# Gated-delta stage: convolution, squares and roots in groups of four tiles behind the slots, heads unrolled, the solver's load ahead of the next weights

**Profiler page.** How to read it: one execution, slowest core, us unless ns; L and a number is a source line. 1 busy time by engine, 2 the same in 40 slices (tenths; PEclk the granted TensorE clock), 3 DMA queues, 4 the chain that set the end, 5 groups by cost and what they waited for, 6 DMA issues and landing times.

```text
span 3593.8 us, 50545 instructions
## 1 busy us (share of the span) xinstructions
PE 3298.9 (92%) x20868; PEld 2917.2 (81%) x20868; DVE 1424.7 (40%) x2171; ACT 473.2 (13%) x810; POOL 126.4 (4%) x89
## 2 busy tenths in 40 slices
PE   6899998899999999898994986999988999999999
PEld 4787787688888777787883875778877999999999
DVE  5457533443220233302045582152012555555443
ACT  2114310000000222210013001222000000000000
POOL 0013200000000000010000000000000000000000
PEclk8999999899989999999996998999999999999999
DMA  9754367565554322233430514213442444444443
GB/s 410 301 223 184 136 263 299 225 241 226 228 230 160 121 93 93 94 143 117 161 141 0 176 47 152 94 56 152 153 167 101 165 166 171 174 166 158 176 167 130
DMA packets 50892, 598.47 MB, mean 167 GB/s; under 512 B 9511, under 2 KB 12086, under 8 KB 13278
## 3 DMA queue, kind: packets, MB, share of 16 engines
q1 hardware_dynamic: 50782, 596.88, 43.6%
HBM read 593.70 MB, written 3.16 MB: 166 GB/s over the span
## 4 chain that ended last, share of the span: by engine, by line
PE 74%; DVE 10%; DMA 9%; DVEq 2%; issue 2%; ACT 2%; SPq 1%; ACTq 0%; POOLq 0%; POOL 0%
PE bank L261 27%; PE bank L1967 22%; PE bank L273 13%; DMA ring<-in_t_mod 9%; DVE E L313 3%; DVE W L1584 2%; PE bank L285 2%; DVE W L1586 1%; PE bank L1981 1%; PE aux L1198 1%; PE bank L351 1%; PE aux L1153 1%; DVE arena L1422 1%; DVE arena L313 1%; PE aux L833 0%
## 5 line engine op out<-in xcount | busy, mean ns | idle before, releaser
L261 PE MATMUL bank<-hT,ring 128*128 128x256 f32 x3328 | 732.6, 384 | 13.4 <-DVE hT L486 8.9
L261 PEld LDWEIGHTS bank<-hT,ring 128*128 128x128 f32 x3328 | 640.4, 193 | 103.2 <-issue 15.1
L261 PE MATMUL bank<-arena,ring 128*128 128x256 f32 x3072 | 686.3, 387 | 25.7 <-DVE arena L1885 10.1
L261 PEld LDWEIGHTS bank<-arena,ring 128*128 128x128 f32 x3072 | 597.5, 195 | 111.5 <-issue 28.1
L273 PE MATMUL bank<-hT,ring 128*128 128x256 f32 x2304 | 535.3, 386 | 43.2 <-DMA ring<-in_t_ga 43.2
L273 PEld LDWEIGHTS bank<-hT,ring 128*128 128x128 f32 x2304 | 432.5, 192 | 118.7 <-issue 64.2
L1967 PE MATMUL bank<-arena,ring 128*128 128x128 f32 x3440 | 396.4, 275 | 0.0
L1967 PEld LDWEIGHTS bank<-arena,ring 128*128 128x128 f32 x3440 | 390.2, 192 | 0.0
L1967 PE MATMUL bank<-hT,ring 128*128 128x128 f32 x1680 | 197.9, 275 | 0.0
L1967 PEld LDWEIGHTS bank<-hT,ring 128*128 128x128 f32 x1680 | 192.8, 192 | 0.1
L313 DVE SCALAR_TENSOR_TENSOR E<-ring,c_act,E 128x512 f32<-128x512 f32 x240 | 180.3, 751 | 18.5 <-issue 0.6
(11 more groups left out here) (379 smaller groups left out, 2827.2 us busy)
## 6 DMA issues: line engine op xcount, KB each, us to landing
ring<-in_t_mod SPq DMA_DIRECT2D x64, 2048.0 KB, 15.3
ring<-in_t_gu SPq DMA_DIRECT2D x44, 2048.0 KB, 7.9
ring<-in_t_out SPq DMA_DIRECT2D x16, 2048.0 KB, 8.0
ring<-in_t_zs SPq DMA_DIRECT2D x16, 2048.0 KB, 7.9
ring<-in_t_down SPq DMA_DIRECT2D x16, 2048.0 KB, 7.4
ring<-in_t_gdn SPq DMA_DIRECT2D x12, 2048.0 KB, 7.8
ring<-in_t_u SPq DMA_DIRECT2D x8, 2048.0 KB, 8.2
ring<-in_t_z SPq DMA_DIRECT2D x8, 2048.0 KB, 8.4
```

Source lines behind the costliest of these rows:

```text
L261: last = nc.tensor.matmul(bank[s][:, T * f:T * f + T], w[:, j, P * f:P * f + P], act[:, j, :], start=j == 0, stop=j == kd - 1)
```

**Timings so far.**

- time, median of three (lowest to highest): 3592.44 us (3591.48 to 3595.39)
- the profiled execution, its span: 3595.81 us, 3593.8 us
- granted TensorE clock, mean: 0.95 of full speed
- TensorE busy; VectorE; ScalarE: 3298.9 us (92%); 1424.7 (40%); 473.2 (13%)
- `gdn` and `za` on TensorE: about 1649 to 1870 us; a slot is drained every 13.8 us
- `gdn`'s loads, median from issue to landing: 7.8 us, 2 MB each
- the solver on VectorE: 1990.7 to 2168.3 us

**Reference program.**

```python
def _l2norm(x):
    return x * lax.rsqrt(jnp.sum(x * x, axis=-1, keepdims=True) + RMS_EPS)

def _causal_short_conv(u, w):              # K = 4 taps
    up = jnp.pad(u, ((0, 0), (K - 1, 0), (0, 0)))
    y = up[:, 0:T] * w[0]
    for j in range(1, K):
        y = y + up[:, j:j + T] * w[j]
    return jax.nn.silu(y)

def _gated_deltanet(q, k, v, z, beta_logit, a_logit, conv_w, a_log, dt_bias, o_norm_w):
    qkv = _causal_short_conv(jnp.concatenate([q, k, v], axis=-1), conv_w)
    q, k, v = ...                          # heads
    q, k = _l2norm(q), _l2norm(k)
    beta = jax.nn.sigmoid(beta_logit)
    g = -jnp.exp(a_log) * jax.nn.softplus(a_logit + dt_bias)
    o = _chunk_gated_delta_rule(q, k, v, g, beta)
    return _rmsnorm(o, o_norm_w) * jax.nn.silu(z)

def _chunk_gated_delta_rule(q, k, v, g, beta):
    g = jnp.cumsum(g.reshape(B, H, N, C), axis=-1)
    decay = jnp.where(incl, jnp.exp(g[..., :, None] - g[..., None, :]), 0.0)
    L = jnp.where(strict, jnp.einsum('bhnik,bhnjk->bhnij', k * beta, k) * decay, 0.0)
    wu = lax.linalg.triangular_solve(eye + L, rhs, left_side=True, lower=True)
    A = jnp.where(incl, jnp.einsum('bhnik,bhnjk->bhnij', q, k) * decay, 0.0)
    ...                                    # scan over the chunks
```

**Modification.** Its parts, all in the gated-delta branch:

- `gdn`'s twelve slots are unrolled on TensorE and ScalarE (`dense_slot` is the body of `dense` for one slot), and work is put behind single slots: the gates behind slot 1, the sums behind 3 and 4, squares behind 5, 7 and 8, the heads' products behind 9, 10 and 11.
- The convolution runs in six groups of four tiles, each as soon as its two slots are drained, from two buffers of four tiles; silu, squares, roots and reciprocals follow by group. The v groups (4 and 5) have only silu and come after the heads on VectorE.
- The decay matrices of all heads are made at once (`dve_decay`, one exponential), with the gates and the triangle already multiplied into `LT`. The heads' loop is unrolled, reads q and k where they lie instead of from staged copies, and uses four banks in turn.
- The sync engine issues the solver's load ahead of `qb`'s weights.

The diff, cut to its core (removed functions stand above):

```diff
-        raw = arena[:, 0:6144].rearrange("p (j n) -> p j n", n=T)
+        raw = [tiles(B(0, 1024 * k, 1024)) for k in range(2)]
+        squares = [B(0, 2048 + 1024 * k, 1024) for k in range(2)]
+        roots = [B(1, 1024 * k, 1024) for k in range(2)]
...
-        Gb, betab = B(0, 0, 2048), B(0, 2048, 2048)
-        wide = [B(5, 0, 2048), B(5, 2048, 2048)]
-        EGb = B(1, 0, 2048)
+        Gb, betab = B(5, 0, 2048), B(5, 2048, 2048)
+        decay = Gb
+        wide = [B(4, 0, 2048), B(4, 2048, 2048)]
+        EGb = B(3, 2048, 2048)
...
+        def act_raw(act, s):
+
+            i, k = s // 4, s % 4
+            b = product_ready(act, "gdn", i, k)
+            if s >= 4:
+                act.wait_ge(conv_ready, s // 2 - 1)
+            nc.scalar.copy(raw[s // 2 % 2][:, 2 * (s % 2):2 * (s % 2) + 2, :],
+                           bank[b][:].rearrange("p (f n) -> p f n", f=2)).then_inc(slot_free[b], 1)
...
+        def dve_conv(dve, it):
...
+            n = BASE["gdn"] + 2 * it + 1
+            dve.wait_ge(slot_free[(n - 1) % RING], (n - 1) // RING + 2)
+            dve.wait_ge(slot_free[n % RING], n // RING + 2)
...
+            x = raw[it % 2]
+            for k in range(4):
+                v.tensor_scalar(conv[:, 4 * it + k, :], x[:, k, :], cw[:, 4 * it + k, 3:4], None, ALU.mult)
+            for tap in range(3):
+                back = 3 - tap
+                dve.drain()
...
+                    to = conv[:, 4 * it + k, back:T]
+                    v.scalar_tensor_tensor(to, x[:, k, 0:T - back], cw[:, 4 * it + k, tap:tap + 1], to, ALU.mult, ALU.add)
             dve.drain().then_inc(conv_ready, 1)
...
+        def act_conv(act, it):
+            act.wait_ge(conv_ready, it + 1)
+            x = conv[:, 4 * it:4 * it + 4, :]
+            last = nc.scalar.activation(x, x, ACT.Silu)
+            if it < 4:
+                act.drain()
+                if it >= 2:
+                    act.wait_ge(hms_ready, 2 * it - 2)
+                last = nc.scalar.activation(tiles(squares[it % 2]), x, ACT.Square)
+                last.then_inc(hsq_ready, 1)
+            else:
+                last.then_inc(v_ready, 1)
...
+        def pe_qk_squares(pe, it):
+
+            pe.wait_ge(hsq_ready, it + 1)
+            for i in (2 * it, 2 * it + 1):
+                if i >= 4:
+                    pe.wait_ge(hms_kept, i - 3)
+                nc.tensor.matmul(A(i % 4), ones[:], squares[it % 2][:, 512 * (i % 2):512 * (i % 2) + 512],
+                                 start=True, stop=True).then_inc(hms_ready, 1)
...
+        def act_qk_roots(act, it):
+            if it >= 2:
+                act.wait_ge(qk_ready, it - 1)
+            for i in (2 * it, 2 * it + 1):
+                act.wait_ge(hms_ready, i + 1)
+                nc.scalar.activation(roots[it % 2][:, 512 * (i % 2):512 * (i % 2) + 512], A(i % 4), ACT.Sqrt,
+                                     bias=eps[:]).then_inc(hms_kept, 1)
+
+        def dve_qk(dve, it):
+            v = nc.vector
+            for i in (2 * it, 2 * it + 1):
+                dve.wait_ge(hms_kept, i + 1)
+                x = roots[it % 2][:, 512 * (i % 2):512 * (i % 2) + 512]
+                v.reciprocal(x, x)
+            dve.drain()
+            x = conv[:, 4 * it:4 * it + 4, :]
+            v.tensor_tensor(x, x, tiles(roots[it % 2]), ALU.mult)
+            dve.drain().then_inc(qk_ready, 1)
...
+        def pe_beta_wide(pe, k):
             pe.wait_ge(cum_kept, 1)
-
-            for k, rhs in ((0, cst("cum")), (1, ident)):
-                if k:
...
+        def act_beta_exps(act):
...
+        def act_decay(act):
+            act.wait_ge(diff_ready, 1)
+            nc.scalar.activation(decay, decay, ACT.Exp).then_inc(decay_ready, 1)
...
+        def dve_decay(dve):
+
+            v = nc.vector
+            for h in range(GH):
+                for f in range(TT):
+                    x = Gb[:, T * h + P * f:T * h + P * f + P]
+                    v.scalar_tensor_tensor(x, x, gcum[:, f, h:h + 1], cst("decay_neg"), ALU.subtract, ALU.add)
+            dve.drain().then_inc(diff_ready, 1)
...
+            for c in range(2):
+                r = slice(CH * c, CH * c + CH)
+
+                def own(x):
+                    return x[r].rearrange("p (a n) -> p a n", n=P)[:, :, CH * c:CH * c + CH]
+
+                to = LT[r].rearrange("p h t n -> p (h t) n")
+                v.tensor_tensor(to, own(decay), own(betab), ALU.mult)
+            dve.drain()
+            for c in range(2):
+                r = slice(CH * c, CH * c + CH)
+                to = LT[r].rearrange("p h t n -> p (h t) n")
+                v.tensor_tensor(to, to, rep(cst("strict")[r], GH * TT), ALU.mult)
+            dve.drain()
...
+        def pe_heads(pe, heads):
+            pe.wait_ge(qk_ready, 4)
+            for h in heads:
+                if h >= 4:
+                    pe.wait_ge(head_done, h - 3)
+                q, k = conv[:, h, :], conv[:, 8 + h, :]
...
-                    nc.tensor.matmul(A(0, P * f, P), kh[:, r], kh[:, r], start=True, stop=True)
+                    nc.tensor.matmul(A(h % 4, P * f, P), k[:, r], k[:, r], start=True, stop=True)
...
-                    last = nc.tensor.matmul(A(1, P * f, P), kh[:, r], qh[:, r], start=True, stop=True)
+                    last = nc.tensor.matmul(A(h % 4, T + P * f, P), k[:, r], q[:, r], start=True, stop=True)
                 last.then_inc(kk_ready, 1)
 
         def dve_heads(dve):
             v = nc.vector
...
+            for h in range(GH):
                 dve.wait_ge(kk_ready, h + 1)
...
+                v.scalar_tensor_tensor(at_all[:, h, :, :].rearrange("p t n -> p (t n)"), A(h % 4, T, T), SCALE,
+                                       decay[:, T * h:T * h + T], ALU.mult, ALU.mult)
                 for c in range(2):
                     r = slice(CH * c, CH * c + CH)
-                    v.tensor_tensor(LT[r, ds(h, 1), :, :].rearrange("p o t n -> p (o t) n"), prod[r, :, CH * c:CH * c + CH],
-                                    rep(cst("strict")[r], TT), ALU.mult)
+                    kk = A(h % 4, 0, T)[r].rearrange("p (t n) -> p t n", t=TT)[:, :, CH * c:CH * c + CH]
+                    v.tensor_tensor(LT[r, h, :, :], kk, LT[r, h, :, :], ALU.mult)
                 dve.drain().then_inc(head_done, 1)
+            q = B(2, 0, 2048)
+            v.scalar_tensor_tensor(q, q, SCALE, EGb, ALU.mult, ALU.mult)
+            dve.drain().then_inc(head_done, 1)
...
-            sp.wait_ge(head_done, GH + 1)
+            sp.wait_ge(head_done, GH)
...
-            for name in ("zc", "zs", "o", "gdn", "za", "qb"):
+            for name in ("zc", "zs", "o", "gdn", "za"):
                 stream(sp, name, tiles_of(name))
             sp_solve(sp)
+            stream(sp, "qb", tiles_of("qb"))
             stream(sp, "kb", tiles_of("kb"))
             stream(sp, "vb", tiles_of("vb"))
             sp_solved(sp)
...
-            dense(pe, "gdn", hT, ready=(h_ready, 12))
+            for s in range(COUNT["gdn"]):
+                dense_slot(pe, "gdn", s // 4, s % 4, hT, ready=(h_ready, 12) if s == 0 else None)
+                if s == 1:
+                    pe_beta(pe)
+                if s == 3:
+                    pe_beta_cum(pe)
+                    pe_beta_wide(pe, 0)
+                if s == 4:
+                    pe_beta_wide(pe, 1)
+                if s == 5:
+
+                    pe.wait_ge(bcast_kept, 2)
+                    pe_qk_squares(pe, 0)
+                    pe_qk_squares(pe, 1)
+                if s == 7:
+                    pe_qk_squares(pe, 2)
+                if s == 8:
+                    pe_qk_squares(pe, 3)
+                if s == 9:
+                    pe.wait_ge(hms_kept, 8)
+                    pe_heads(pe, range(0, 4))
+                if s == 10:
+                    pe_heads(pe, range(4, 6))
+                if s == 11:
+                    pe_heads(pe, range(6, 8))
             dense(pe, "za", hT)
-            pe_beta(pe)
-            pe_head_squares(pe, 0, B(0), 8)
-            pe_beta_sums(pe)
-            pe_heads(pe)
             dense(pe, "qb", hT)
             dense(pe, "kb", hT)
             dense_rows(pe, "vb", hT)
...
-            drain_to(act, "gdn", raw)
+            for s in range(COUNT["gdn"]):
+                act_raw(act, s)
+                if s == 1:
+                    act_beta(act)
+                if s == 2:
+                    act_conv(act, 0)
+                if s == 3:
+                    act_beta_cum(act)
+                    act_beta_wide(act, 0)
+                if s == 4:
+                    act_beta_wide(act, 1)
+                    act_beta_exps(act)
+                    act_conv(act, 1)
+                    act_decay(act)
+                if s == 5:
+                    act_qk_roots(act, 0)
+                    act_qk_roots(act, 1)
+                if s == 6:
+                    act_conv(act, 2)
+                if s == 7:
+                    act_qk_roots(act, 2)
+                    act_conv(act, 3)
```

(102 more changed lines are left out.)

**Estimate beforehand.** The prediction took TensorE to bound this part, idling only in the block between `za` and `qb` and ahead of `ga`. Sum: 3592 - 65 (block) - 43 (wait ahead of `ga`) = 3484 us, range 3471 to 3506.

**After the run.** New time over old: 0.9697, so faster.

The changed kernel takes 3483.31 us (median of four, 3482.72 to 3484.84) against 3592.84: ratio 0.9697, 95% interval 0.9685 to 0.9709, so 109.5 us faster. The profiled execution has a span of 3482.7 us, 111.1 less than before.

What follows compares the result with a forecast made beforehand.

Steps and rivals of the forecast that it cites:

- The block shrinks from 103 to 38 us: TensorE's block between `za` and `qb`, 1870 to 1973 us, hidden among `gdn`'s slots: 103 becomes 38, a gain of 65.
- 34 matmuls at full clock: The block's matmuls, moved among `gdn`'s slots, stay on TensorE's path but at full clock: estimated 34 us from 45.
- 4 handshakes: Among `gdn`'s slots, 4 us allowed for new handshakes (sums to copy to wide sums) and for the last heads.
- VectorE and ScalarE have room: Their work of the stretch 1810 to 1973 sums to 90 and 43 us, against twelve slots of 166 us.
- The solver starts some 52 us earlier as TensorE counts it: Solver begins some 20 us into `za`, not 17 us into `qb`, its load perhaps 5 us later behind `za`'s last weights.
- the 43 us go: TensorE's 43 us without matmuls ahead of `ga` (2140 to 2183) vanish, with about 9 to spare.
- Slower, if TensorE waits out the other engines' work at the new places: In-order queues expose 90 + 43 us beside 34 us of matmuls: 167 against 146 saved, 3613 us; chance of slower 0.03.

**Why the prediction was right, and which of its terms were off.**

The forecast was 3484 us and the time is 3483.3. The main cause: a block of 103 us between two dense stretches, in which TensorE waited 58 us for the other engines, was spread behind the twelve slots of `gdn`, where it costs 36 us; and the solver, which starts 54 us earlier in TensorE's work because the heads end early and its load goes ahead of `qb`'s weights, no longer holds TensorE 43 us ahead of `ga`.

- **The block shrinks from 103 to 38 us, of which 34 matmuls at full clock and 4 handshakes.** The total came close, its terms did not. Measured 36.3: the inserted groups held TensorE 33.6 us, of which 0.3 are a wait, and the two slots behind the gates took 30.3 us instead of 27.6. (`gdn` grew by 1.2 us more, in its first two slots, ahead of all inserted work.) TensorE hardly waited, since all results but one, the cumulative sums, were there some 5 us or more before it asked for them. "At full clock" missed on two sides. The forecast's own rows (9.0 us at a clock of 0.64, 19.8 at 0.71, 16.3 at 0.50) make an estimated 28 us at full clock, if each window's clock holds for its matmuls, not 34. And the gates did not run at it: behind slot 1 they took 11.1 us at a granted clock of 0.61, and the slot behind them was slowed too, an estimated 7 us together. Six us too much for the matmuls, 4 too much for the handshakes and 7 left out for the clock nearly cancel: that the sum held is partly luck.
- **Where those 66 us come from.** Of the block's 102.8 us 58 were waits, of which 0.3 are left. TensorE's own work fell from 44.9 to 33.3 us, as most of it now runs at a clock of 1.0 and not at a mean of 0.61, less the 2.7 us of the slowed slots. With the same functions at the old place it was still 43.8 us, at 0.66.
- **VectorE and ScalarE have room.** From the end of `gdn`'s first slot to the solver's start they worked 90.5 and 48.7 us (foreseen 90 and 43), 75 and 46 of it under `gdn`, and TensorE waited out only the 0.3 us. (That `gdn`'s whole window shows 90.7 for VectorE is a coincidence: 15.9 of it is other work in the first slot.) With the same functions put behind `za` instead, TensorE waited 47 us in a block of 91, and the kernel was only 14 us faster than before. The changed kernel with only `qb`'s weights loaded ahead of the solver's input again, as in that run, was 64 us faster. So it is the place that is worth 50 us, and not the shorter head loop.
- **The solver starts some 52 us earlier as TensorE counts it, and the 43 us go.** It starts 54 us earlier (18.6 us into `za`, with 55.3 us of `za` in all, instead of 17.6 us into `qb`; 55.3 - 18.6 + 17.6). Behind `za`'s last weights the way through memory took 17.5 us instead of 14.7, so 2.8 us more where 5 were allowed. `ga`'s first load landed at 2062.8; TensorE arrived at 2072.0, with 9 us to spare, the forecast's figure.
- **This term needs both parts.** With the heads early but `qb`'s weights loaded first, a wait of 45.9 us ahead of `ga` came back (64 us saved instead of 109). With only the order changed in the kernel before, nothing was gained (ratio 0.9997): 21.8 us of the wait moved from `ga` to `qb`. The prediction did not part the two.
- **Slower, if TensorE waits out the other engines' work at the new places (3613 us).** It did not happen: 0.3 us of waits between the start of `gdn` and `ga`; the chain through the stretch is TensorE's own.

The Trainium skill, on the page "Perfetto Trace Analysis", section "Optimization Strategy", says that where the most contended engine changes over time, interleaving those regimes may help besides tuning each. These runs agree: tuning the block where it stood gave 14 us, interleaving it 50 more.

**What to carry to other kernels.**

Work that alternates between engines cost its whole latency here where it stood alone (103 us), and little more than its matmuls where it stood behind dense slots (36). Place each group so that its inputs are there some microseconds before (here 5 or more), and read in the trace whether the other engines' sums fit. An early result was worth nothing here while its store and load sat in an issue queue behind loads that wait for free slots, and moving them ahead was worth nothing while the result was late: price the two together. Look for what the freed chain was holding up further on (here a wait 167 us behind the block was two fifths of the gain).

**What the hardware showed.**

TensorE's granted clock fell while the profile shows the engine busy without a break. Windows of TensorE in the kernel after, from the end of a dense slot through the gates (64 matmuls of 128x16, from 1676.7) into the next slot (from 1687.8); columns: stretch, length, busy (count), granted clock, DMA share, GB/s.

```profile
1670.00:1676.50 6.50, 6.50 (x32) 1.00 0.05 20
1676.50:1679.00 2.50, 2.50 (x24) 1.00 0.50 98
1679.00:1682.00 3.00, 3.00 (x17) 0.54 0.78 317
1682.00:1685.00 3.00, 3.00 (x16) 0.50 0.72 300
1685.00:1687.60 2.60, 2.60 (x13) 0.50 0.02 6
1687.60:1690.00 2.40, 2.40 (x7) 0.50 0.00 0
1690.00:1694.00 4.00, 4.00 (x14) 0.64 0.00 0
1694.00:1698.00 4.00, 4.00 (x20) 1.00 0.00 0
```

The clock was 1.0 (2.4 GHz) when the narrow matmuls began, fell to 0.5 (1.2 GHz) while they ran back to back, and came back some microseconds into the dense slot. It fell in the same group in the kernel before (1.0 in the first 3.7 us, 0.67 in the last 5) and with the functions behind `za` (1.0, then 0.53 and 0.50). Weights were being loaded meanwhile, at up to 317 GB/s, but that alone does not do it: under a load of 426 GB/s the dense slot just ahead kept 1.0 (1667 to 1670 us).

At the rate of their first 2.5 us (24 of them) all 64 would have taken 6.7 us; they took 11.1, and the two slots behind 2.7 us more than two others: an estimated 7 us for one group of narrow matmuls, with no idle time in the records. The amount varies: in the run with `qb`'s loads first the group took 9.6 us. That another place for them would avoid it was not tried.
